# Order of the first expert's low parts, a separate load of one list column, and positions in three products

## The diff under test

Positions of a pair of tiles are computed with three products of up to 64 columns in place of five of 32. The first column of the lists is loaded by a transfer of its own, with a semaphore of its own, which is all that the first gather waits for. VectorE's order becomes: two low parts, table, three low parts, low part of the rows, three low parts.

```diff
             def positions(u):
-                for i in range(2):
-                    out = M[:, P + i * E:P + (i + 1) * E]
-                    mm(out, C["earlier"], mask[:, i, :], start=True, stop=False)
-                    last = mm(out, C["ones"], carry[:, :], start=False, stop=(i == 0))
-                last = mm(out, C["ones"], mask[:, 0, :], start=False, stop=True)
-                last.then_inc(pos_filled, 1)
+                both = M[:, P:P + 2 * E]
+                mm(both, C["earlier"], mask[:, :, :].rearrange("p i e -> p (i e)"), start=True, stop=False)
+                mm(both[:, E:2 * E], C["ones"], mask[:, 0, :], start=False, stop=False)
+                mm(both.rearrange("p (i e) -> p i e", i=2), C["ones"],
+                   carry[:, :].unsqueeze(1).to_broadcast([P, 2, E]), start=False, stop=True).then_inc(pos_filled, 1)
...
+        first_list_landed = sem("first_list_landed")
...
-            sp.dma_start(lists[:, :, :].rearrange("p a b -> p (a b)"), io["list_rows"]).then_inc(lists_landed, 16)
+            sp.dma_start(lists[:, 0, :], io["list_rows"][:, 0:2]).then_inc(first_list_landed, 16)
+            sp.dma_start(lists[:, 1:LIST_COLS, :].rearrange("p a b -> p (a b)"), io["list_rows"][:, 2:2 * LIST_COLS]
+                         ).then_inc(lists_landed, 16)
...
-            pool.wait_ge(lists_landed, 16)
+            pool.wait_ge(first_list_landed, 16)
...
             gather(0)
+            pool.wait_ge(lists_landed, 16)
             pool.wait_ge(table_ready, 1)
...
             tt(live, live, live, ALU.mult).then_inc(of_block_ready, 1)
-            dve.wait_ge(counted, 3)
-            copy(table[:, :, :].rearrange("p a b -> p (a b)"), H[0:1, 0:TABLE_ROWS * NJ]).then_inc(table_ready, 1)
...
-            def split_gate_up(e, slot):
-                for k in range(DC):
+            def split_gate_up(e, slot, chunks=range(DC)):
+                for k in chunks:
                     dve.wait_ge(gu_high_ready, DC * e + (k + 1))
                     low(gu_lo[:, k, :], raw_chunk(slot, k), gu_hi[:, k, :]).then_inc(gu_low_ready, 1)
...
-            split_gate_up(0, 0)
+            split_gate_up(0, 0, range(0, 2))
+            dve.wait_ge(counted, 3)
+            copy(table[:, :, :].rearrange("p a b -> p (a b)"), H[0:1, 0:TABLE_ROWS * NJ]).then_inc(table_ready, 1)
+            split_gate_up(0, 0, range(2, 5))
             split_x(0)
+            split_gate_up(0, 0, range(5, DC))
```

## What the kernel has to compute

```python
scores = jax.nn.sigmoid(h @ router_w)                  # group, then top 2 of its 8 experts
order = jnp.argsort(e_flat)                            # rows of one expert together
counts = jnp.bincount(e_flat, length=N_EXPERTS)
padded = (counts + MOE_BLOCK - 1) // MOE_BLOCK * MOE_BLOCK
dest = pstart[e_s] + jnp.arange(tk) - start[e_s]       # position of a row in its expert
xin = hf[buf_tok].reshape(n_blocks, MOE_BLOCK, d)      # blocks of 128 gathered rows
y = (jax.nn.silu(xb @ w_gate[e]) * (xb @ w_up[e])) @ w_down[e]
out = zeros.at[buf_tok].add(y * buf_g[:, None])
```

## Baseline

| | before |
|---|---|
| median of 3 runs | 1844.53 us (1842.39 to 1845.03) |
| profiled execution: its own time, its span | 1843.98 us, 1842.2 us |
| TensorE (PE) busy | 1638.7 us, 89% |
| VectorE (DVE) busy | 1323.3 us, 72% |
| ScalarE (ACT) busy | 932.0 us, 51% |
| GpSimd (POOL) busy | 313.0 us, 17% |
| TensorE busy in 650 to 700 us / 830 to 873 us | 50.00 us / 9.05 us |
| TensorE busy, granted clock, 873 to 890 us | 4.74 us, 0.50 |
| TensorE busy in 1000 to 1700 us | 99.8% or more of each 100 us |

### Profiler output for the unedited kernel

The page is one execution under the profiler, slowest core; times in us unless marked ns, Lnnn a source line. Parts: engine busy times, 40 slices in busy tenths (PEclk is TensorE's granted clock), DMA queues, the critical chain, the costliest instruction groups (busy, mean ns, idle before and its releaser), DMA issues. The chain is left out here.

```text
span 1842.2 us, 28375 instructions
## 1 busy us (share of the span) xinstructions
PE 1638.7 (89%) x8112; PEld 1291.1 (70%) x8113; DVE 1323.3 (72%) x2001; ACT 932.0 (51%) x1499; POOL 313.0 (17%) x312
## 2 busy tenths in 40 slices
PE   3999888986899999992699999999999999999950
PEld 2777567874577777771578888888888888888840
DVE  5578867894567888875668977785767856665938
ACT  2312362224666666631546856573555645444728
POOL 0000100000100111113131423223122321211213
PEclk9999898997899999995799999999999999999985
DMA  7657765324733333324696998889688887776657
GB/s 301 232 191 255 247 216 183 92 80 167 282 115 115 115 115 115 104 83 173 238 364 205 391 358 329 288 290 333 218 287 252 287 301 253 269 241 196 200 153 316
DMA packets 116324, 412.33 MB, mean 224 GB/s; under 512 B 11761, under 2 KB 47857, under 8 KB 87588
## 3 DMA queue, kind: packets, MB, share of 16 engines
q1 hardware_dynamic: 95508, 342.10, 49.1%
q0 software_dynamic: 19744, 68.20, 14.6%
q10 hardware_dynamic: 1008, 1.22, 0.2%
HBM read 332.77 MB, written 80.81 MB: 225 GB/s over the span
## 5 line engine op out<-in xcount | busy, mean ns | idle before, releaser
L2025 ACT CAST gate_up_hi<-gate_up_raw 128x1024 fp32r (+1 forms) x256 | 265.6, 1052 | 92.5 <-PE psum_up L1966 64.5
L2168 DVE TENSOR_TENSOR gate_up_lo<-gate_up_raw,gate_up_hi 128x1024 fp32r<-128x1024 f32 x256 | 300.3, 1220 | 11.6 <-ACT gate_up_hi L2025 2.0
L491 PE MATMUL proj_bank<-x_hi,w_hi 128*128 128x512 f32 x448 | 182.3, 407 | 22.1 <-DVE w_lo L603 15.7
L492 PE MATMUL proj_bank<-x_lo,w_hi 128*128 128x512 f32 x448 | 177.9, 397 | 0.0
L493 PE MATMUL proj_bank<-x_hi,w_lo 128*128 128x512 f32 x448 | 177.8, 397 | 0.0
L1961 PE MATMUL psum_gate<-gate_up_hi,x_hi 128*128 128x512 f32 x392 | 158.2, 404 | 11.0 <-DVE x_lo L2168 7.1
L1975 PE MATMUL psum_y<-down_hi,h_hi 128*128 128x512 f32 x392 | 158.8, 405 | 4.7 <-DVE h_lo L2168 4.7
L2168 DVE TENSOR_TENSOR down_lo<-down_raw,down_hi 128x1024 fp32r<-128x1024 f32 x128 | 150.8, 1221 | 8.9 <-ACT down_hi L2033 5.1
L669 DVE SCALAR_TENSOR_TENSOR conv<-y_win,cw,conv 128x1008 f32<-128x1008 f32 (+1 forms) x120 | 154.0, 1283 | 3.0
L1962 PE MATMUL psum_gate<-gate_up_lo,x_hi 128*128 128x512 f32 x392 | 154.4, 394 | 0.0
L1963 PE MATMUL psum_up<-gate_up_hi,x_hi 128*128 128x512 f32 x392 | 154.1, 393 | 0.0
(11 more groups left out here) (294 smaller groups left out, 3347.1 us busy)
## 6 DMA issues: line engine op xcount, KB each, us to landing
gate_up_raw<-in_w_gate_up SPq DMA_DIRECT2D x128, 1024.0 KB
down_raw<-in_w_down SPq DMA_DIRECT2D x64, 1024.0 KB, 6.1
x_raw<-in_ada_w SPq DMA_DIRECT2D x16, 1024.0 KB, 4.8
w_raw<-in_w_in SPq DMA_DIRECT2D x28, 512.0 KB, 5.7
x_raw<-in_xT SPq DMA_DIRECT2D x16, 512.0 KB, 9.7
q_kept<-q_stage SPq DMA_DIRECT2D x32, 256.0 KB, 2.8
q_tile<-q_kept SPq DMA_DIRECT2D x16, 512.0 KB, 4.2
wo<-w_out_kept SPq DMA_DIRECT2D x8, 1024.0 KB, 13.0
```

The source lines that it names most:

```text
L491: mm(bank[:, :], w_hi[side][:, k, :], x_hi[m][:, k, :], start=(k == 0), stop=False)
L492: mm(bank[:, :], w_hi[side][:, k, :], x_lo[m][:, k, :], start=False, stop=False)
L2025: nc.scalar.copy(gu_hi[:, k, :], raw_chunk(slot, k)).then_inc(gu_high_ready, 1)
L2168: return tt(out, raw, high.bitcast(F32), ALU.subtract)
```

## On the chip

The edit hardly moved the run time (-0.45%).

| | before | after |
|---|---|---|
| median | 1844.74 us (6 runs, 1842.39 to 1845.18) | 1835.90 us (6 runs, 1834.87 to 1838.01) |
| ratio to before | | 0.9955, 95% interval 0.9942 to 0.9967 |
| profiled execution: its own time, its span | 1843.98 us, 1842.2 us | 1838.01 us, 1836.1 us |

The kernel became 8.8 us faster by the medians, where 7.6 us was forecast. The profiled execution after is the slowest of its six, so the two traces differ by 6.1 us only; they are used for where the time went, not for its size.

The account below looks back on a forecast made before the run. TensorE was taken to set the order in the attention stage and at the experts' start, where it waits for VectorE. Terms 2.0 + 0.9 + 4.7 = 7.6 us off 1844.5 gave 1837.0 us, 8 in 10 between 1833.5 and 1842.0.

Parts of the forecast that it names:

- TensorE is the limit of the attention stage, so its fewer products shorten it: Attention stage, 650 to 700 us: TensorE always busy; three products for five save 0.46 us per pair, about 2 us.
- two weight loads: A positions product in the attention stage takes 0.23 us, at 32 or somewhat more columns, since its weight loads fill it.
- The last pair stands in the open tail and gives 0.9 us: Last pair's positions: VectorE waits 2.44 us for five products; three take off about 0.9 us before the last list entries.
- Two low parts ahead of the table, three between it and the rows, so the first product comes 4.7 us sooner: Start of the experts: rows' low part done at 885.3, first product at about 885.4 instead of 890.17, saving 4.7 us.
- The list's first column lands about 1 us sooner: Start of the experts: first column lands about 1 us sooner than 876.4, so gather and cast move to 883.5.
- TensorE's chain carries the gain to the end: After the first expert product: the 4.7 us saved there is carried by TensorE's chain to the kernel's end.
- The way to slower: the 8-byte pieces land later than the whole list: Start of experts: column lands late, index copy held until 884, TensorE starts at 893, ending 1846.5 us; chance of slower 0.03.

## Afterwards

### Why the prediction was right

The forecast was 1837.0 us (1833.5 to 1842.0); 1835.9 us was measured, 8.8 us below before. The main cause is two parts of about the same size. The low part of the first gathered rows no longer stands behind all eight low parts of weights on VectorE: from the load of the lists to the first expert product 12.1 us pass where 17.0 us passed. Of these 4.9 us 3.4 come from moving three low parts behind it, and 1.5 from doing two others while VectorE waited for the table. And positions need three products in place of five, which shortens the path to the experts by 4.2 us. Each alone took the kernel from 1844.18 to 1840.9 us (ratios 0.9983 and 0.9984).

That the sum came so near is in part luck. Its gains were too small by 1.5 us (7.6 for 9.1 us), and it had no term for what TensorE loses afterwards, 1.8 us by the two traces; the two nearly cancel. The traces give about 7.2 us net, from 1090 to 1762 us, and the measured 8.8 us has an interval from 6.1 to 10.7 us, which holds 7.2, 7.6 and 9.1 alike.

- **TensorE is the limit of the attention stage, so its fewer products shorten it.** Held. With the positions alone the traces part by 0.42 us at each of six pairs. The forecast had 0.46 us and five pairs, which is 2.3 us and was entered as about 2; there are six in the full stretch, 2.5 us. It took a product of somewhat more than 32 columns to be no longer than one of 32, and that nearly holds: 64 columns cost 0.03 us more. The reason it gave, two weight loads, is not in the rows that it cites; the trace of before does show two loads for each product, one pair every 0.22 us.
- **The last pair stands in the open tail and gives 0.9 us.** Held, with 0.81 us. The forecast left out that the seventh pair's products, too, lie in the path there (TensorE at half clock, 0.83 us): it counted six of the eight pairs. That is the term that was mis-sized: positions came to 4.2 us where 2.9 us was summed.
- **Two low parts ahead of the table, three between it and the rows, so the first product comes 4.7 us sooner.** Held: 4.9 us in the trace. With the order changed alone the first product came 4.6 us sooner; with the three late low parts put back ahead of the rows it came 3.4 us later again, and the kernel took 1839.95 us.
- **The list's first column lands about 1 us sooner.** It landed 1.6 us sooner, and it was worth 0.3 to 0.4 us: alone it left the kernel at 1844.81 us beside 1844.18 us (ratio 1.0003), because the rows, once there, waited for VectorE in the old order. Only in the new order does the rows' cast come near the limit.
- **TensorE's chain carries the gain to the end.** Only in part; the forecast had no loss here. In the two profiled executions 2.6 of the 8.7 us that had been gained at the first product came back: 1.1 us in the first block, whose products ran 5.7 us at the lower clock instead of 3.6; 0.5 us by the third, where a second stretch at the lower clock lasted 3.5 us instead of 2.3; 0.2 us by 1090 us; nothing at all from there to 1762 us (the difference stays within 0.04 us); and 0.8 us from there to the end. The first two do not belong to this one execution alone: the traces of all five kernels with a new order on VectorE lost 0.7 to 1.1 us and then 0.4 to 0.5 us there against the trace of before, the two with the old order 0.45 and 0.2 us (positions alone) and nothing (first column alone). The last 0.8 us says little of the change: from the last block's `hidden` to the reload for the last layer norm 27.5 us pass in the trace of before and 27.8 to 28.3 us in all seven others, with or without the new order.
- **The way to slower: the 8-byte pieces land later than the whole list.** It didn't happen; they were used 1.6 us after the issue, where the whole list was used after 3.25 us. (The 1846.5 us given for this way doesn't follow from its steps: a first product at 893 for 890.17, with no gain in the attention stage, is 2.8 us on 1844.5, or 1847.3 us.) The second gather's index copy was held behind VectorE's low parts, as feared for the first one, but no one waited for it.

What isn't settled: what sets the length of the stretches at the lower clock. At the start of the experts it is 4.9 to 5.7 us in the five traces with a new order and 3.2 to 4.4 us in the three with the old one; in the second stretch 3.1 to 3.5 and 1.9 to 2.7 us. TensorE's idle time ahead of the first product does not explain it: it was 6.84 us before the change, with 3.6 us at the lower clock, and 6.84 us with six low parts between the table and the rows, with 5.3 us. One trace of each kernel can't tell a cost of the new order from chance, and no run tried it by itself; if it is a cost, it takes about 1 us from what the order gains. The two parts alone add to 6.6 us and their union without the separate column took 6.8 us, while the whole change took 8.8 us beside another set of runs; with intervals of about 2 us each way these agree, and the single terms are better read from the traces.

### What to carry to other kernels

On an engine that runs in program order, look at a stage's start for the instruction that another engine waits for, and count what stands ahead of it that nobody needs yet; here three instructions of 1.15 us each, moved behind it, gave 3.4 us at the first product of a one-core kernel that was 89% busy on TensorE. An input that lands sooner is worth nothing while its reader is held by order: fix the order first, then measure what the landing is worth. Where TensorE has no idle time, even tiny products count, and they are to be counted at all of their places, those in the half-clock tail at double price.

### What the runs showed of the hardware

- **A GpSimd copy of one element per partition waits for a whole run of VectorE's subtractions.** The copy of the row index takes 0.18 us when VectorE is idle (in the kernel that had no low part between the table and the rows). Started while VectorE works through low parts with both inputs in SBUF, it took 1.81 us after the change, 5.45 us before it and 7.35 us with the first column loaded alone, and each time it ended within 0.1 us of the last of them (880.23 and 880.17 after, 888.97 and 888.92 before). The Trainium skill, "SBUF — State Buffer", section "Who interferes with whom", says that a VectorE instruction with two SBUF inputs contends with a GpSimd instruction that reads SBUF, and calls the ports that they share an exclusive lock. The traces agree. In them the copy was not let in between two of the back-to-back instructions either, over up to seven in a row.
- **Columns are nearly free in a small fp32 product.** At a granted clock of 1.00 the first product of a group takes 0.24 us to the next start with 32 columns and 0.27 us with 64, the last one 0.32 and 0.35 us; so one product of 64 is much cheaper than two products of 32.
- **The same instructions end up to 3 us apart from one execution to the next.** Up to 521 us all eight kernels run the same instructions, yet the first `logit_parts` stood at -1.46 to +1.62 us in the others against the trace of before. Differences of spans below that say little unless they are counted from an event that is the same in both.
